# Cached keys turned in 32 by 32 blocks on VectorE, and decode scores as 32 by 32 products

### What is the reference?

```python
k_all = jnp.concatenate([gather_past(cache_k[i], page_table), ks_], axis=1)
v_all = jnp.concatenate([gather_past(cache_v[i], page_table), vs], axis=1)
...
def fox_attention(q, k, v, c_q, c_k, q_offset, q_block):
    ...
        s = jnp.einsum('btkgd,bskd->bkgts', qi, k, preferred_element_type=F32) * scale
        logits = s + (cqi[..., :, None] - ck[..., None, :])
        ...
        p = jax.nn.softmax(jnp.where(causal, logits, -jnp.inf), axis=-1)
        return jnp.einsum('bkgts,bskd->btkgd', p.astype(v.dtype), v)
...
mix_p = fox_attention(qp, kp, vp, c_p, c_p, 0, FOX_Q_BLOCK)
mix_s = fox_attention(qs, k_all, v_all, c_s[:, past_len:], c_s, past_len, qs.shape[1])
hp = hp + mix_p @ w_o[i]
hs = hs + mix_s @ w_o[i]
hp = hp + sq_relu_mlp(hp, mlp_norm[i], w_up[i], w_down[i])
hs = hs + sq_relu_mlp(hs, mlp_norm[i], w_up[i], w_down[i])
```

### Which lines change?

The page is no longer turned on TensorE. VectorE turns each 32 by 32 block of the loaded page, SBUF to SBUF, into `k_blocks`; ScalarE takes no part. A sequence's scores are 64 products of 32 rows by 16 columns of queries on 256 columns of keys, in sixteen positions of the array, each sum of four over the four blocks of the head dimension, into four banks in place of two. The queries of all sequences are stored in DRAM once and loaded again so that every group of 32 partitions holds them all. The banks of PSUM are given out anew, the logits are taken in four instructions for one, and the first two weight units of the output projection are loaded when the last sequence is scored.

```diff
-        kcT, _, o = at("kcT", [P, 2, NKV, 4 * P], F32, o)
+        k_blocks, _, o = at("k_blocks", [P, NKV * DB, NPG, R], F32, o)      # DB = HD // R = 4
+        q_rows, _, o = at("q_rows", [P, DB, NB, NKV, RQ], F32, w_raw_at)
-        SCORE_BANK, PAGE_BANK, PT_BANK, OUT_BANK, SEQ_BANK = 0, 2, 4, 5, 6
+        SCORE_BANK, SEQ_BANK, PT_BANK, OUT_BANK = 0, 2, 6, 7
+        KV_BANK, SEQ_COLS = 6, NPG * R
+        TURN_BANK, SV_BANK, NEW_BANK = SEQ_BANK, SEQ_BANK + 2, SEQ_BANK + 3
...
 SyncE, ahead of the loop
-            for u in range(U_O, U_O + 2):
-                k = u - U_O
-                load_unit(u // 4, u % 4, cols(w_o_v, k % 2, (k // 2) * P))
+            sp.wait_ge(q_stored, Q_STORED)
+            sp.wait_ge(w_lo_made, U_V + 6)
+            for j in range(DB):
+                sp.dma_start(q_rows[:, j].rearrange("p b g r -> p (b g r)"),
+                             q_store[j * R:(j + 1) * R, :].unsqueeze(0).to_broadcast([P // R, R, NB * NH * DS])
+                             ).then_inc(q_loaded, 16)
 SyncE, in slot SEQ_SLOT[NB - 1] + 1
+                        sp.wait_ge(seq_scored, NB)
+                        for k in range(2):
+                            load_unit((U_O + k) // 4, (U_O + k) % 4, cols(w_o_v, k, 0))
...
 GpSimd
             pool.wait_ge(head_done, NKV + NH)
+            nc.gpsimd.tensor_copy(q_all..., kq[:, NKV:NKV + NH, SEQ:T]...).then_inc(q_packed, 1)
+            pool.wait_ge(q_packed, 1)
+            pool.dma_start(q_store, q_all).then_inc(q_stored, 16)
...
 ScalarE, even pages (and VectorE, odd pages)
-                nc.scalar.copy(kcT[:, p // 4, :, (p % 4) * P:(p % 4 + 1) * P],
-                               ps[:, PAGE_BANK, :].rearrange("p (g n) -> p g n", g=NKV)).then_inc(kcT_act, 1)
 VectorE, every page
+            def turn_page(n):
+                b, p = n // NPG, n % NPG
+                dve.wait_ge(page_loaded[p], 16 * (b + 1))
+                if p == 0 and b:
+                    dve.wait_ge(seq_scored, b)
+                nc.vector.transpose(out=k_blocks[:, :, p, :], in_=k_slot(p).rearrange("p (n d) -> p n d", d=R)
+                                    ).then_inc(k_turned, 1)
             def s_logits(b):
-                dve.wait_ge(half_scored, 2 * b + 2)
-                nc.vector.scalar_tensor_tensor(out=sprob[:, 0:PAST], in0=psf[:, SEQ_BANK * 512:SEQ_BANK * 512 + PAST],
-                                               scalar=SCALE, in1=c_dec[:, k], op0=ALU.mult, op1=ALU.subtract
-                                               ).then_inc(s_logit, 1)
+                dve.wait_ge(seq_scored, b + 1)
+                for i in range(DB):
+                    ins = nc.vector.scalar_tensor_tensor(out=logits_of[:, i],
+                                                         in0=seq_half[:, i].rearrange("p (n r) -> p n r", r=R),
+                                                         scalar=SCALE, in1=gates_of[:, i],
+                                                         op0=ALU.mult, op1=ALU.subtract)
...
 TensorE
-            def turn_page(n):
-                ...
-                for g in range(NKV):
-                    ins = pe.transpose(ps[:, PAGE_BANK + n % 2, g * P:(g + 1) * P], k_slot(p)[:, g * P:(g + 1) * P], ident[:])
-                ins.then_inc(k_turned, 1)
             def score_seq(b):
-                pe.wait_ge(kcT_act, NPG // 2 * (b + 1))
-                pe.wait_ge(kcT_dve, NPG // 2 * (b + 1))
+                pe.wait_ge(k_turned, NPG * (b + 1))
...
-                for half in range(2):
-                    for g in range(NKV):
-                        ins = pe.matmul(ps[g * R:(g + 1) * R, SEQ_BANK + half, :], q_pack[:, k, g, :], kcT[:, half, g, :],
-                                        start=True, stop=True)
-                    ins.then_inc(half_scored, 1)
+                for j in range(DB):
+                    for i in range(P // R):
+                        rows = slice(i * R, (i + 1) * R)
+                        for g in range(NKV):
+                            ins = pe.matmul(ps[g * R:g * R + RQ, SEQ_BANK + i, 0:SEQ_COLS], q_rows[rows, j, b, g, :],
+                                            k_blocks[rows, g * DB + j].rearrange("p n r -> p (n r)"),
+                                            start=j == 0, stop=j == DB - 1)
+                ins.then_inc(seq_scored, 1)
```

More of the change, by code:

```diff
@@ L39, in fox_layer @@
     RQ = GRP * DS
+    DB = HD // R
     NU = NH * QT
@@ L184, in fox_layer @@
         assert o <= vT_at + 4 * NKV * T
+        q_rows, _, o = at("q_rows", [P, DB, NB, NKV, RQ], F32, w_raw_at)
+        assert o <= w_raw_at + 4 * 2 * UC * P
         v_tok, _, o = at("v_tok", [P, QT, KVC], F32, w_raw_at + 4 * 2 * UC * P)
@@ L200, in fox_layer @@
         late_v = row0[:].rearrange("p (t d) -> p t d", d=P)
+        q_all = tmp_c[:, 0, 0:NB * NH * DS]
         lf_page, _, _ = at("lf_page", [P, NB * NPG, NH], F32, kq_at + 4 * T * (NKV + NH - 4))
@@ L206, in fox_layer @@
         c_rows = nc.dram_tensor("c_rows", [NH, SEQ], F32).ap()
+        q_store = nc.dram_tensor("q_store", [P, NB * NH * DS], F32).ap()
         u_rows = nc.dram_tensor("u_rows", [DFF // P // 2, P, 7, HALF], F32).ap()
         c_cache = nc.dram_tensor("c_cache", [NB, NH, NPG, PAGE], F32).ap()
-        SCORE_BANK, PAGE_BANK, PT_BANK, OUT_BANK, SEQ_BANK = 0, 2, 4, 5, 6
+        SCORE_BANK, SEQ_BANK, PT_BANK, OUT_BANK = 0, 2, 6, 7
+        KV_BANK, SEQ_COLS = 6, NPG * R
+        TURN_BANK, SV_BANK, NEW_BANK = SEQ_BANK, SEQ_BANK + 2, SEQ_BANK + 3
+        seq_half = ps[:, SEQ_BANK:SEQ_BANK + DB, 0:SEQ_COLS]
         def row_of(n):
@@ L233, in kv_move @@
         def kv_move(n):
-            src = ps[:, SEQ_BANK + n % 2, :]
+            src = ps[:, KV_BANK + n % 2, :]
             if n == 4:
@@ L320, in fox_layer @@
         k_turned = sem("k_turned")
-        kcT_act = sem("kcT_act")
-        kcT_dve = sem("kcT_dve")
+        q_stored, Q_STORED = pages_loaded, 16 + 16
+        q_loaded, Q_LOADED = gain_loaded, 64 + 16 * DB
+        seq_zeroed, SEQ_ZEROED = csum_evac, 3 + 1
         new_scored = sem("new_scored")
@@ L327, in fox_layer @@
         cdec_zeroed = sem("cdec_zeroed")
-        half_scored = sem("half_scored")
+        seq_scored = sem("seq_scored")
         s_small = sem("s_small")
@@ L606, in _ @@
                         load_c_dec(b + 2)
+                    if b == NB - 1:
+                        sp.wait_ge(seq_scored, NB)
+                        for k in range(2):
+                            load_unit((U_O + k) // 4, (U_O + k) % 4, cols(w_o_v, k, 0))
             sp.wait_ge(pv_done, LATE)
@@ L836, in _ @@
             pool.wait_ge(head_done, NKV + NH)
+            nc.gpsimd.tensor_copy(q_all.rearrange("p (b n i) -> p b n i", b=NB, i=DS),
+                                  kq[:, NKV:NKV + NH, SEQ:T].rearrange("p n (b i) -> p b n i", i=DS)
+                                  ).then_inc(q_packed, 1)
+            pool.wait_ge(q_packed, 1)
+            pool.dma_start(q_store, q_all).then_inc(q_stored, 16)
             nc.gpsimd.memset(c_dec[:], 0.0).then_inc(cdec_zeroed, 1)
@@ L1015, in take_spT @@
                 act.wait_ge(s_turned, b + 1)
-                nc.scalar.copy(spT[:].rearrange("p n r -> p (n r)"), psf[:, SEQ_BANK * 512:(SEQ_BANK + 2) * 512]
+                nc.scalar.copy(spT[:].rearrange("p n r -> p (n r)"), psf[:, TURN_BANK * 512:(TURN_BANK + 2) * 512]
                                ).then_inc(spT_made, 1)
@@ L1035, in _ @@
                     nc.scalar.copy(late_v, v_tok[:, :, (NKV - 1) * P:NKV * P]).then_inc(kv_act, 1)
-                for n in pages_of(u):
-                    if n % 2 == 0:
-                        take_kT(n)
                 if u >= TURN_LAG and u - TURN_LAG < NU:
@@ L1583, in invert @@
                 nc.vector.reciprocal(rinv[:, u % NPS:u % NPS + 1], rsum[:, u % NPS:u % NPS + 1]).then_inc(rinv_made, 1)
-            def take_kT(n):
+            def turn_page(n):
                 b, p = n // NPG, n % NPG
[L1588 to L1592, removed]
+                dve.wait_ge(page_loaded[p], 16 * (b + 1))
[3 more added lines that the diff above has]
+                                    ).then_inc(k_turned, 1)
             def s_biases(b):
@@ L1604, in s_logits @@
                 k = b % 2
-                dve.wait_ge(half_scored, 2 * b + 2)
-                nc.vector.scalar_tensor_tensor(out=sprob[:, 0:PAST], in0=psf[:, SEQ_BANK * 512:SEQ_BANK * 512 + PAST],
-                                               scalar=SCALE, in1=c_dec[:, k], op0=ALU.mult, op1=ALU.subtract
-                                               ).then_inc(s_logit, 1)
+                dve.wait_ge(seq_scored, b + 1)
+                logits_of = sprob[:, 0:PAST].rearrange("p (n i r) -> p i n r", i=DB, r=R)
+                gates_of = c_dec[:, k].rearrange("p (n i r) -> p i n r", i=DB, r=R)
+                for i in range(DB):
[3 more added lines that the diff above has]
+                                                         op0=ALU.mult, op1=ALU.subtract)
```

(52 more changed lines are left out.)

### What did one profiled run look like?

How to read it: one execution, slowest core, us unless ns; L and a number is a source line. 1 busy time by engine, 2 the same in 40 slices (tenths; PEclk the granted TensorE clock), 3 DMA queues, 4 the chain that set the end, 5 groups by cost and what they waited for, 6 DMA issues and landing times.

```text
span 2132.0 us, 43238 instructions
## 1 busy us (share of the span) xinstructions
PE 2084.3 (98%) x16707; PEld 2022.2 (95%) x16707; DVE 1582.5 (74%) x2531; ACT 1031.0 (48%) x1959; POOL 305.4 (14%) x473
## 2 busy tenths in 40 slices
PE   9999999998999999999999999999999999999999
PEld 7999997776999989999999999989999999999998
DVE  6766654555433698888888888899878888888876
ACT  6333324555332455555555555565545455555554
POOL 2410002543111331111111111110000000000000
PEclk9999999999999999999999999999999999999999
DMA  5323335883232245555555545485455555554553
GB/s 168 96 82 89 89 94 194 273 254 99 70 88 82 58 119 155 141 147 145 144 145 143 152 137 156 133 275 166 138 151 138 145 140 149 139 145 137 165 170 106
DMA packets 436568, 299.60 MB, mean 141 GB/s; under 512 B 17586, under 2 KB 407444, under 8 KB 436420
## 3 DMA queue, kind: packets, MB, share of 16 engines
q1 hardware_dynamic: 423284, 265.41, 44.3%
q0 software_dynamic: 13088, 32.26, 4.5%
q10 hardware_dynamic: 48, 0.02, 0.0%
HBM read 259.16 MB, written 38.47 MB: 140 GB/s over the span
## 4 chain that ended last, share of the span: by engine, by line
PE 84%; DVE 6%; DMA 3%; ACT 3%; issue 2%; SPq 1%; POOL 0%; ACTq 0%; DVEq 0%
PE ps L2420 10%; PE ps L2423 10%; PE ps L2422 10%; PE ps L2482 9%; PE ps L2484 8%; PE ps L2483 8%; PE ps L2083 7%; PE ps L2084 7%; PE ps L2087 7%; DMA d_raw<-u_rows 3%; PE ps L2261 1%; DVE w_lo L1897 1%; PE ps L2286 1%; PE ps L2334 1%; PE ps L2315 1%
## 5 line engine op out<-in xcount | busy, mean ns | idle before, releaser
L2482 PE MATMUL ps<-d_fac,w_hi 128*128 128x272 f32 x1792 | 523.5, 292 | 10.7 <-DVE w_lo L1897 5.2
L2484 PE MATMUL ps<-d_fac,w_lo 128*128 128x272 f32 x1792 | 518.1, 289 | 0.0
L2483 PE MATMUL ps<-d_fac,w_hi 128*128 128x272 f32 x1792 | 516.4, 288 | 0.0
L2083 PE MATMUL ps<-act_lo,w_hi 128*128 128x272 f32 x1280 | 351.6, 292 | 1.9 <-DVE act_lo L1647 1.9
L2482 PEld LDWEIGHTS ps<-d_fac,w_hi 128*128 128x128 f32 x1792 | 337.2, 188 | 16.9 <-issue 12.9
L2084 PE MATMUL ps<-act_hi,w_hi 128*128 128x272 f32 x1280 | 346.7, 289 | 0.0
L2483 PEld LDWEIGHTS ps<-d_fac,w_hi 128*128 128x128 f32 x1792 | 337.7, 188 | 0.0
L2484 PEld LDWEIGHTS ps<-d_fac,w_lo 128*128 128x128 f32 x1792 | 337.1, 188 | 0.0
L2087 PE MATMUL ps<-act_hi,w_lo 128*128 128x272 f32 x1280 | 266.2, 289 | 0.0
L2083 PEld LDWEIGHTS ps<-act_lo,w_hi 128*128 128x128 f32 x1280 | 242.1, 189 | 5.4 <-issue 3.8
L2084 PEld LDWEIGHTS ps<-act_hi,w_hi 128*128 128x128 f32 x1280 | 242.1, 189 | 0.0
(11 more groups left out here) (288 smaller groups left out, 4419.0 us busy)
## 6 DMA issues: line engine op xcount, KB each, us to landing
w_raw<-in_w_up SPq DMA_DIRECT2D x128, 512.0 KB, 6.1
w_raw<-in_w_down SPq DMA_DIRECT2D x100, 512.0 KB, 5.0
w_raw<-in_w_qkv SPq DMA_DIRECT2D x48, 512.0 KB, 3.7
u_rows<-t_buf POOLq DMA_DIRECT2D x128, 136.0 KB, 2.1
d_raw<-u_rows SPq DMA_DIRECT2D x31, 544.0 KB, 3.9
w_raw<-in_w_o SPq DMA_DIRECT2D x32, 512.0 KB, 4.0
v_page<-in_cache_v SPq DMA_DIRECT2D x64, 256.0 KB, 5.2
d_raw<-u_rows SPq DMA_DIRECT2D x31, 408.0 KB, 5.6
```

The lines of the kernel that those rows point to most:

```text
L2083: pe.matmul(out[:, a, :], wh, l[:, cols], start=start, stop=False)
L2482: pe.matmul(out, wh[:, c % 4], lo, start=start and c == 0, stop=False, skip_group_check=not start)
L2483: pe.matmul(out, wh[:, c % 4], hi, start=False, stop=False, skip_group_check=not start)
L2484: ins = pe.matmul(out, wl[:, c % 4], hi, start=False, stop=c == UC - 1, skip_group_check=not start)
```

### How long did it take before?

| what | value |
|---|---|
| time, median of 3 runs (lowest to highest) | 2134.49 us (2134.4 to 2134.5) |
| the profiled execution's span | 2132.0 us |
| PE busy in it | 2084.3 us, 98% |
| DVE busy | 1582.5 us, 74% |
| ACT busy | 1031.0 us, 48% |
| POOL busy | 305.4 us, 14% |
| PE in the chain that ended last | 84% |
| mean granted clock of TensorE | 0.996 |

### What was expected?

It took TensorE's list to bound the attention loop: 35 us of page turns and 15 us of scorings leave, 31 us of products come, net 19 us less; 5 us given back for waits leaves 14 us, so 2120 us, between 2106 and 2141.

### What happened to the run time?

New time over old: 1.0028, so close to no change.

| | before | changed |
|---|---|---|
| time, median of 7 runs each (lowest to highest) | 2134.49 us (2132.82 to 2137.26) | 2141.14 us (2136.63 to 2142.25) |
| ratio to before, 95% interval | 1 | 1.0028 (1.0018 to 1.0038) |
| the profiled execution's span | 2132.0 us | 2140.5 us |

The kernel became slower by 0.28%, 6.65 us. The forecast was 14 us faster.

The account below looks back on a forecast made before the run.

Parts of the forecast that it names:

- TensorE's list sets the pace there, and what leaves it should mostly come off the end: Attention loop, 353 to 500 us: TensorE, busy 135.7 of 147 us, bounds it, so work taken off it mostly shortens the kernel.
- 19 us less TensorE work: Attention loop: TensorE loses about 35 us of page turns and 15 us of old scorings, and gains 31 us of products.
- The scoring was forecast at 3.9 us, 31 us for eight: New scoring on TensorE: 128 instructions a sequence, at the pace of 64 small value instructions in 1.95 us.
- I give back 5 us: Attention loop: 5 us allowed for VectorE and TensorE waiting for one another at every sequence, which leaves 14 us gain.
- VectorE's added load: Attention stage: 64 turns, 39 us, replace 22 us of copies; logits may add 2 us; about 100 of 130 us, under TensorE.
- The query round trip by DRAM and the late weights: The round trip lies under the value projection and the late weights have several slots to land; no time was charged.
- The rival, that products in different row groups don't overlap: New scoring: 7.7 us a sequence, 61 us in all, net 11 us more, 2146 us; chance of slower overall 0.22.

### Why was the prediction wrong?

The main cause of the outcome is that the scoring of a sequence is a step for which VectorE stands and behind which the prompt units stand, and that the change made this step longer: in the profiles the eight scorings took 27.4 us in place of 15.4 us, while the work that left TensorE brought nothing at the end. Two sets of runs show it. With half of the score products, 1.46 us a scoring, the changed kernel took 2133.99 us in place of 2141.14 us; with a few wide products put in front, so that TensorE was held 2.9 us again, it took 2140.72 us. Between these two the eight scorings grew by 12.4 us in the profiles and the time by 6.7 us, about 0.5 us per us (roughly between 0.3 and 0.8 by the intervals of the two ratios). And with about 33 us of idle transposes put back on TensorE, at about the place where the page turns had stood, the changed kernel took 2143.62 us, 2.5 us more, with intervals that overlap.

By that rate the 12.0 us that the scorings grew are worth about 6 us, an estimate, and the kernel became slower by 6.65 us. About half of the growth is the new form itself, 2.70 us in place of 1.92 us, 6.2 us for eight. The other 5.8 us came in three scorings: one of 3.83 us, part of it at the lower clock, one of 3.46 us with a short pause, and one of 6.59 us with a stop of 2.96 us inside. How the loss divides between the two halves isn't shown. Nor did any run let VectorE do other work while a scoring lasts: its wait for the scores went with the time (19.3 us, 4.9 us with half of the products, 15.6 us with the wide ones in front), but that it, and not TensorE's being held, carries the delay is argued.

Point by point:

- "TensorE's list sets the pace there, and what leaves it should mostly come off the end": this step failed. A share of busy time of 92% didn't mean that the end hung on it. TensorE, VectorE, ScalarE and GpSimd hand each prompt unit round in order, and in the changed kernel work on TensorE at about the place of the page turns filled waits, as the idle transposes show. When the page turns left, TensorE waited 22.3 us in place of 4.8 us for one of ScalarE's copies. With that copy moved ahead in ScalarE's list, the wait came up at the next one, 20.8 us, and the time was 2142.92 us. In the kernel before the step was partly right: with three of four page transposes left out, some 25 us of TensorE work, it took 2123.65 us, 12 us less, of which 5.9 us had come by the start of the MLP in the profile.
- The forecast of 19 us less TensorE work was too high as well: from 340 us to the start of the MLP TensorE was busy 369.9 us before and 359.8 us after, 10.1 us less. Why it is no more isn't worked out; part of it may be that more of the work ran at the lower clock (0.96 in the mean, 0.99 before).
- The scoring was forecast at 3.9 us, 31 us for eight, and counted only as TensorE work among other work. It took 27.4 us, so less than forecast, but 12.0 us more than the old one, and on the path.
- "I give back 5 us" for the two engines' waiting for one another at every sequence: named rightly, and too small. VectorE stood 19.3 us at seven of the turns, 5.9 us of it behind the stop.
- VectorE's added load: a turn was forecast at 0.61 us and took 0.70 us. It mattered little. With the turns cut to a quarter the changed kernel took 2139.42 us, 1.7 us less, and with 32 more copies of 0.69 us on VectorE the kernel before took 2133.78 us, against 2135.7 us for the kernel before run beside it.
- The query round trip by DRAM and the late weights cost under 1 us each in the profile, as forecast.
- The rival, that products in different row groups don't overlap, didn't come true: it priced a scoring at 7.7 us, and an ordinary one took 2.70 us. The Trainium skill says on the page "TensorEngine Tiling (Array Packing)", Key Properties: "Different tiles can execute LdWeights and Matmul in parallel"; the trace agrees, with 2.70 us in place of 7.7 us. The rival's 2146 us lies nearer to the measured time than the forecast of 2120 us by chance: the kernel is slower by a way that the prediction had not priced.

What stays open is what VectorE's turns, the lower clock of TensorE and the stop inside one scoring each cost. The run with the wide filler has no such stop and is as slow, so a loss of this size doesn't need the stop; and with half of the products the mean clock was 0.94 in place of 0.92 and the loss was gone, so it isn't the clock by itself. Also open: why leaving out page transposes brought 12 us in the kernel before, while the changed kernel with half of the products, which has no page turns on TensorE and shorter scorings than before, was no faster than the kernel before (2133.99 us against 2135.6 us beside it). About 7 of the 12 us came in the last product, which was left as it was.

### What carries over to other kernels?

An engine that is busy 92% of a stage can still be filling waits: before work is moved off it, look whether its gaps are short because the work is on the path or because there is just enough of it, and try it by putting idle work there. A step for which another engine stands, such as a scoring between two halves of that engine's list, has its price in length, not in load; shorten it or let the waiting engine have something else to do, before moving work between engines. Work that is moved to an engine with room may cost nothing, and bring nothing.

### What did the runs show of the hardware?

TensorE's clock fell behind its gaps more often than before. The timeline of the kernel after shows a gap of 4.38 us and what came behind it:

```profile
376.57 0.87 PE L2287 MATMUL ps<-ident,probs 128*128 128x128 f32 x3 [4.38 <-ACT pT L1012]
...
380.03 3.83 PE L2319 MATMUL ps<-k_blocks,q_rows 32*16 32x256 f32 x128
```

The granted clock was 0.50 for the first of these lines, which is the lower of its two levels, 1.2 GHz. Over the scoring the mean was 0.65, and it took 3.83 us in place of 2.70 us. Over the 200 us from 340 to 540 us the mean was 0.92 against 0.98 before, and 0.97 with the idle transposes; by that the clock has a price for single steps, but in the run with the idle transposes the time didn't come back with it.

In four profiles (the changed kernel as it is, with a quarter of each page turned, with ScalarE's copy moved ahead, and with 64 small transposes added) TensorE stopped for 1.8 to 3.5 us inside a scoring with nothing to wait for that the profile shows, three times behind the 112th of the 128 product instructions of sequence 6, counted from 0 (weight loads not counted). With the 64 small transposes added ahead, the stop lay behind the 111th of sequence 4. With the idle transposes one pause of 0.5 us was seen in a scoring, and with half of the products none. It looks like instructions that came late, as the stop moved when instructions were added ahead; that is a guess, which the trace doesn't show directly.
